# Two-layer mLSTM, sparse attention and SwiGLU trunk: three LayerNorms taken token tile by token tile, with fewer products of constants ahead of the transposes

## The diff under test

The products of constants ahead of the transposes become 0 and 1 (first norm; tile 0, tile 1), 3 and 4 (second), 1 and 0 (third, where 4 more stand between the router's logits of tile 0 and the transposes of tile 1). The output projection finishes tile 0 ahead of tile 1's third chunk, and its transposes come earlier. The first norm of each layer uses `norm_by_tile`, and `layer_norm` goes. In layer 0 the first gate's products run tile by tile, with tile 1's transposes between the two tiles. ScalarE and VectorE make one dense or expert weight chunk less ahead of the norm, and make it within the norm instead.

```diff
@@ x_transposes (TensorE)
                         if of_tile and t:
                             of_tile(0)
-                        keep_clock((12, 0 if of_tile else 4)[t], filler)
+                            keep_clock(4, 2)
+                        keep_clock(((0, 1), (3, 4), (1, 0))[stage - 1][t], filler)
                         pe.wait_ge(x_ready, (stage - 1) * T + t + 1)
@@ output projection (TensorE)
+                at_transposes(1)
                 pe.wait_ge(xs_lo, XS_MIX[l] + 3)
                 pe.wait_ge(lo_ok, run.count(3))
                 for c in range(2):
                     projected(0, 2, c)
-                at_transposes(1)
-                for c in range(2):
-                    i = projected(1, 2, c)
-                i.then_inc(w_read, 1)
                 pe.wait_ge(xs_lo, XS_MIX[l] + 4)
                 pe.wait_ge(lo_ok, run.count(4))
                 for c in range(2):
                     projected(0, 3, c).then_inc(op_mm[l], 1)
                 for c in range(2):
+                    i = projected(1, 2, c)
+                i.then_inc(w_read, 1)
+                for c in range(2):
                     i = projected(1, 3, c)
...
-                x_transposes(2 * l + 1, logits if l else None)
+                if l:
+                    x_transposes(3, logits)
+                else:
+                    x_transposes(1, tiles=(0,))
@@ units (TensorE), for the dense gate of unit 0
+                def first_gates(chunks):
+                    for t in range(tiles):
+                        if t:
+                            x_transposes(1, tiles=(t,), filler=3)
+                        for n, i in enumerate(chunks):
+                            pe.wait_ge(lo_ok, run.count(i + 1))
+                            pe.wait_ge(xs_lo, XS_DENSE + 2 * t + n + 1)
+                            r = product(bank[t][:, 0:w], run, i, lambda kk: x_of(t, 4 * n + kk), run.shapes[i][0],
+                                        slice(0, w), n == 0, n == len(chunks) - 1)
+                            if t == T - 1:
+                                r.then_inc(w_read, 1)
@@ attention (ScalarE)
-                for i in range(2):
-                    split_hi(turn_run(0) if l else dense_run(), i)
-                norm_rsqrt(l, 0)
+                split_hi(turn_run(0) if l else dense_run(), 0)
+
+                def of_tile(t):
+                    rsqrt_start(l, 2 + t, mv[:, t, 1:2], rs[:, t:t + 1])
+                    if t == 0:
+                        split_hi(turn_run(0) if l else dense_run(), 1)
+                        if l == 0:
+                            split_hi(dense_run(), 2)
+
                 if l == 0:
-                    x_evacuate(1)
+                    x_evacuate(1, ahead=of_tile)
                 else:
                     for t in range(T):
+                        of_tile(t)
                         act.wait_ge(x_ready, 2 * T + t + 1)
@@ dense (ScalarE): the first two chunks' units start at chunk 3
-                        if i + 2 < last:
+                        if done <= i + 2 < last:
@@ attention (VectorE)
-                layer_norm(l, 0, x_tok, residual)
+                def low_parts(t):
+                    x_lo(XS_DENSE, groups=(2 * t, 2 * t + 1))
+                    if t == 0:
+                        split_lo(dense_run(), 1)
+
+                norm_by_tile(l, 0, residual, None if l else low_parts)
                 if l:
                     split_lo(turn_run(0), 1)
@@ dense (VectorE)
-                x_lo(XS_DENSE)
                 run = dense_run()
-                split_lo(run, 1)
```

More of the change, by code:

```diff
@@ L874, in last_downs @@
                                 r.then_inc(tile0_mm, 1)
+                def first_gates(chunks):
[9 more added lines that the diff above has]
+                                r.then_inc(w_read, 1)
                 for part, u, chunks in stops:
                     w = width(u)
+                    if part == "gate" and tiles == T and u == 0:
+                        first_gates(chunks)
+                        continue
                     if part == "down" and tiles == T and u >= n_units - 2:
@@ L905, in units @@
                             else:
-                                if tiles == T and part == "gate" and u == 0:
-                                    pe.wait_ge(xs_lo, XS_DENSE + 2 * t + n + 1)
                                 r = product(bank[(0 if part == "gate" else 2) + t][:, 0:w], run, i,
@@ L1068, in rsqrt_start @@
                 fn(r, r, ACT.Exp, scale=-0.5).then_inc(rs_ok[l], 1)
-            def norm_rsqrt(l, which):
-                for t in range(T):
-                    rsqrt_start(l, 2 + T * which + t, mv[:, t, 1:2], rs[:, t:t + 1])
             def split_hi(run, i):
@@ L1212, in attention, with units @@
                         copy(xg[:, t, 0, :], x_tok[:, t, :]).then_inc(xg_hi, 1)
-            def units(run, stops, base, n_units, tiles, width, last, second_gate=None, last_up=None):
+            def units(run, stops, base, n_units, tiles, width, last, second_gate=None, last_up=None, done=2):
                 def hidden(u):
@@ L1243, in dense @@
                 silu_tables()
-                units(run, dense_stops(), 0, len(DENSE), T, lambda u: DENSE[u][1], N_DENSE)
+                units(run, dense_stops(), 0, len(DENSE), T, lambda u: DENSE[u][1], N_DENSE, done=3)
                 exp_ln_tables()
@@ L1329, in rsqrt_finish @@
                 link(stt(r, b, 1.5, r, ALU.add, ALU.mult))
[L1331 to L1350, removed]
             def norm_by_tile(l, which, residual, of_tile):
```

## The program it belongs to

```python
def layer_norm(x, g, b):
    mu = jnp.mean(xf, -1, keepdims=True)
    var = jnp.mean(jnp.square(xf - mu), -1, keepdims=True)
    return (xf - mu) * lax.rsqrt(var + LN_EPS) * g + b

for l in range(DEPTH):                                   # DEPTH = 2
    proj = x @ w_in[l]
    ...                                                  # mLSTM heads and sparse attention
    mix = jnp.concatenate([ml_out, at_out], -1) @ w_out[l]
    x = layer_norm(ALPHA * x + mix, ln1_g[l], ln1_b[l])
    if l % 2 == 0:
        ffn = swiglu(x, ffn_w_gate[j], ffn_w_up[j], ffn_w_down[j])        # width 2816
    else:
        ffn = moe_ffn(x, w_router, b_router, w_gate, w_up, w_down)         # top 2 of 8, width 3584
    x = layer_norm(ALPHA * x + ffn, ln2_g[l], ln2_b[l])
```

## Baseline

| | before |
|---|---|
| time, median of 3 | 1511.02 us (1510.69 to 1512.79) |
| the profiled execution's own time | 1511.83 us |
| its span | 1510.0 us |
| PE busy | 1483.2 us (98%) |
| PEld (weight loads, beside PE) | 1229.0 us (81%) |
| DVE busy | 1205.0 us (80%) |
| ACT busy | 929.4 us (62%) |
| mean granted TensorE clock | 0.995 |
| HBM traffic | 284 GB/s over the span |
| chain that ended last | PE 93%, DVE 4%, issue 2% |

### One profiled run, no edit

One profiled execution on the slowest core, in us unless ns is written; L12 is line 12 of the kernel. 1 busy time (PEld: TensorE's weight loads), 2 busy tenths in 40 slices (PEclk: granted clock), 3 DMA queues, 4 the chain that ended last, 5 costly groups with the idle time before them and its releaser, 6 DMA issues.

```text
span 1510.0 us, 18872 instructions
## 1 busy us (share of the span) xinstructions
PE 1483.2 (98%) x7113; PEld 1229.0 (81%) x7113; DVE 1205.0 (80%) x1191; ACT 929.4 (62%) x777; POOL 22.7 (2%) x27
## 2 busy tenths in 40 slices
PE   9999999999999999999999999999999999999995
PEld 8868888888868888888878888888888888888884
DVE  4985644546885898998888899889899889889887
ACT  5443444334533477767767777777777777777773
POOL 1010000000010000000000000000000000000000
PEclk9999999999999999999999999999999999999998
DMA  9533555535333399999999999999999999999991
GB/s 340 182 122 107 196 188 182 190 117 195 112 110 142 138 350 369 368 358 374 338 342 372 367 358 370 373 328 350 367 369 361 369 345 338 381 369 360 374 365 67
DMA packets 171745, 430.47 MB, mean 285 GB/s; under 512 B 6752, under 2 KB 23264, under 8 KB 155392
## 3 DMA queue, kind: packets, MB, share of 16 engines
q1 hardware_dynamic: 170688, 423.29, 77.9%
q0 software_dynamic: 960, 5.86, 1.1%
HBM read 428.08 MB, written 1.05 MB: 284 GB/s over the span
## 4 chain that ended last, share of the span: by engine, by line
PE 93%; DVE 4%; issue 2%; ACT 0%; DMA 0%; SPq 0%; DVEq 0%; ACTq 0%
PE bank L561 25%; PE bank L563 25%; PE bank L562 25%; PE bank L548 4%; PE bank L857 2%; PE bank L517 2%; PE bank L596 1%; PE bank L597 1%; PE bank L949 1%; PE bank L598 1%; PE bank L962 1%; PE bank L721 1%; DVE work L1772 1%; DVE split L1377 1%; DMA ring<-w_in 0%
## 5 line engine op out<-in xcount | busy, mean ns | idle before, releaser
L1377 DVE TENSOR_TENSOR split<-ring,split 128x2048 fp32r<-128x2048 f32 (+1 forms) x397 | 900.5, 2274 | 210.3 <-ACT split L1081 209.9
L1081 ACT CAST split<-ring 128x2048 fp32r<-128x2048 f32 (+1 forms) x397 | 753.5, 1899 | 245.8 <-PE bank L563 236.2
L561 PE MATMUL bank<-split,xs 128*128 128x512 f32 (+3 forms) x1248 | 485.6, 389 | 7.9 <-DVE hs L1655 4.1
L563 PE MATMUL bank<-split,xs 128*128 128x512 f32 (+3 forms) x1248 | 478.0, 383 | 0.0
L562 PE MATMUL bank<-split,xs 128*128 128x512 f32 (+3 forms) x1248 | 477.2, 382 | 0.0
L561 PEld LDWEIGHTS bank<-split,xs 128*128 128x128 f32 x1248 | 235.8, 189 | 53.1 <-issue 6.8
L563 PEld LDWEIGHTS bank<-split,xs 128*128 128x128 f32 x1248 | 235.1, 188 | 44.8
L562 PEld LDWEIGHTS bank<-split,xs 128*128 128x128 f32 x1248 | 235.5, 189 | 41.6
L561 PE MATMUL bank<-split,hs 128*128 128x512 f32 x536 | 209.5, 391 | 0.0
L563 PE MATMUL bank<-split,hs 128*128 128x512 f32 x536 | 208.6, 389 | 0.0
L562 PE MATMUL bank<-split,hs 128*128 128x512 f32 x536 | 208.6, 389 | 0.0
(11 more groups left out here) (212 smaller groups left out, 916.1 us busy)
## 6 DMA issues: line engine op xcount, KB each, us to landing
ring<-moe_gate SPq DMA_DIRECT2D x112, 1024.0 KB, 7.0
ring<-moe_up SPq DMA_DIRECT2D x112, 1024.0 KB, 7.2
ring<-moe_down SPq DMA_DIRECT2D x112, 1024.0 KB, 6.9
ring<-w_in SPq DMA_DIRECT2D x16, 1024.0 KB, 9.0
ring<-ffn_gate SPq DMA_DIRECT2D x11, 1024.0 KB, 5.1
ring<-ffn_up SPq DMA_DIRECT2D x11, 1024.0 KB, 5.1
ring<-ffn_down SPq DMA_DIRECT2D x11, 1024.0 KB, 5.0
ring<-w_out SPq DMA_DIRECT2D x8, 1024.0 KB, 4.8
```

Of the source, the lines that this page charges most:

```text
L561: mm(o, ah, hi[:, kk, cols], start=first and kk == 0, stop=False)
L563: r = mm(o, al, hi[:, kk, cols], start=False, stop=last and kk == k - 1)
L1081: copy(run.parts(i)[0], run.raw(i)[:, 0:k * n].rearrange("p (k n) -> p k n", k=k)).then_inc(hi_ok, 1)
L1377: tt(lo, run.raw(i)[:, 0:k * n].rearrange("p (k n) -> p k n", k=k), hi.bitcast(F32), ALU.subtract).then_inc(lo_ok, 1)
```

## Expected

TensorE was taken to bound the kernel, with 93% of the chain that ended last. Three norm terms of 2.6, 2.5 and 1.9 us summed to 7.0 us, 1504.0; it took 1504.4 us, range 1502.0 to 1508.0, since some waits would not close exactly.

## Timing with the edit

The edit hardly moved the run time (+0.28%).

The kernel after took 1516.35 us, the median of 8 runs (1513.25 to 1519.04), against 1511.78 us before (8 runs, 1509.91 to 1513.68): a ratio of 1.0028 with a 95% interval of 1.0019 to 1.0036. The change made the kernel slower by 0.28%, 4.6 us, where 7 us less were forecast.

The account below looks back on a forecast made before the run.

Parts of the forecast that it names:

- three terms: At the three norms ahead of the expert stage: gains of 2.6, 2.5 and 1.9 us, summing to 7.0 us.
- First norm: First residual starts near 139.7 instead of 142.60, gate near 150.1 instead of 155.50, its second tile ends near 163.8: 2.6 us gained.
- Second norm: With three products of constants, transposes start near 346.9, low parts near 349.4, and all that follows comes 2.5 us earlier.
- Third norm: Tile 0's transposes move from 494.74 to 490.4, tile 1's only from 499.10 to 497.1: 1.9 us gained.
- The step that failed: Expert stage: products follow with hardly a gap, so whatever a norm gives up ahead comes off the end; sum 7.0 us.
- The way to the other side: First gate: new gaps lower the clock, its 48 products take twice 10.9 us, ending near 1515; slower given 0.04.
- the granted clock of the kernel before: TensorE's granted clock in the kernel before, claimed to be 1.00 from 145 to 513.
- new gaps of 2.5 us: New idle gaps of about 2.5 us on TensorE, near 147.6 and 347.9, replace constants.
- the gap of 1.13 us: Gap at the second norm of the kernel before, said not to have lowered the clock.
- 0.89 for faster: Whole kernel: chance 0.89 that the change makes it faster, beside 0.07 for the same and 0.04 for slower.

## Looking back

### Why the prediction was wrong

**The main cause.** The kernel became slower because the change took 121 instructions out of TensorE's program ahead of the loop over the experts, and so moved the loop against the blocks in which TensorE fetches its program (one packet of 16 KB for every 256 instructions in the trace). At each of the loop's two jumps back TensorE then idled 2.4 us and once more 1.1 to 2.3 us, instead of 0.95 us once, and in the profiled execution the clock fell as well: 9.8 us lost in the trace, against 6.2 us that the three norms had gained by then. With 121 waits that were already met put ahead of the loop, which bring it back to its old place, the changed kernel took 1506.37 us instead of 1516.35. With 135 of them, which bring the loop of the kernel before to the place that it has in the changed one, that one took 1521.05 us instead of 1511.93. With 256, one whole block, the changed kernel took 1516.31 us, as without.

**The norms, step by step.** The forecast was 7.0 us from three terms, and they were nearly right.

- First norm, 2.6 us forecast from tile-by-tile work and an earlier first residual: 1.3 us in the changed kernel. The order of the work came out as described (TensorE waits for VectorE's low parts, which stand behind the second tile's statistics). TensorE's gap of 2.13 us ahead of the gate was followed by the lower clock for some seven matmuls. With four products of constants in the gap the term was 2.8 us, and it was also 2.8 us in an execution where the clock stayed up behind a gap of 2.09 us without them.
- Second norm, 2.5 us forecast for three products of constants in place of twelve ahead of the transposes: 2.6 us. TensorE's wait for the low parts grew to 2.19 us and did not lower the clock.
- Third norm, 1.9 us forecast from earlier transposes of both tiles: 2.3 us, since the second tile's transposes came 0.4 us sooner than reckoned.

**The step that failed.** The prediction said that in the expert stage the products follow each other with hardly a gap, so that whatever a norm gives up ahead of it comes off the end. It counted the removed constants as time only, and put at nothing, without a reason, what their removal does to the jumps of the loop behind them; that missing term is the 9.8 us. The constants are instructions too, and here the number of instructions ahead of the loop set what each jump back cost. The trace of before already had the sign: the same idle time of 0.95 us, put down to "issue", at both jumps, the longest within the expert stage but for one at its very end. Read as the cost of a fetch at a jump, it would have called for the question what becomes of it when the loop moves.

**The way to the other side.** The prediction named the clock as the strongest way to a slower kernel, with the first gate's 48 products all at the lower level and 1515 us. The clock did fall at the first norm, but it came back after some seven matmuls and cost about 1.5 us, not 10.9. That the measured time lies near 1515 is no merit of that step: the cause was another.

The prediction also said that the granted clock of the kernel before was 1.00 from 145 to 513 us. That was a mean, rounded. Within that time stands a gap of 2.36 us, and behind it a stretch of some 3 us at the lower level. The kernel before, first a row of its timeline and then windows (window, its length, PE busy, granted clock, DMA share, GB/s):

```profile
321.25 0.58 PE L561 MATMUL bank<-split,xs 128*128 128x256 f32 x1 [2.36 <-DVE hs L1655]
```

```profile
318.00:321.00 3.00, 0.89 (x8) 1.00 0.66 233
321.00:324.00 3.00, 2.75 (x13) 0.52 0.02 5
324.00:327.00 3.00, 3.00 (x25) 0.91 0.40 99
```

This was the row to judge new gaps of 2.5 us by, and not the gap of 1.13 us that the prediction went by. It cost 1.4 us against an execution in which the clock stayed up there, so it bore out a small loss, and not a gate run at the lower level throughout.

**The chances.** 0.89 for faster rested on time that was truly saved: with the loop where it was, the changed kernel is faster, 0.9966 of before (0.9950 to 0.9981), and with four products of constants put back at the first norm as well it took 1504.45 us. That is 5.6 and 7.5 us less than before, of 7.0 forecast. What was missing was a chance for what the removal does to the rest of the program.

**Blocks and jumps.** The Trainium skill, in Runtime: NRT & Kernel Launch, section Instruction fetch mechanics, says that instructions are refilled in 16 KiB blocks of 256, and that a taken branch whose target isn't held forces a fetch of the target's block before execution goes on. The trace agrees: a 16 KB packet for every 256 instructions, and one or two at each jump. The cost of a jump here was 0.9 to 1.3 us of idle TensorE at one place of the loop and 3.5 to 4.7 us at another.

What stays open is which of the two ends of the loop does how much: moving its start moves its end as well, and no run parted them. Nor was it tried whether other places are better than that of before. That a missing block is what ends each gap is read from the times of the packets; the runs show the place, and leave the mechanism argued. Gaps and lower clock can be told apart by the traces: the gaps are 6.3 us of the 9.8 us and the clock most of the rest. In the profiled execution of the changed kernel with 256 waits the gaps came with the clock at its full level, and the two jumps then lost 7.0 us of lead; so the gaps alone take about what the norms gain (6.2 us in the changed kernel, 7.7 us in this execution), and the lower clock, where it comes, makes the kernel slower than before.

### What to carry to other kernels

When instructions are added or taken away ahead of a loop, look at the loop's jumps back in the trace as well as at the place of the change: idle time marked "issue", also in the middle of a product, is the sign, and so is idle time put down to an engine that had been done for microseconds (3.5 us here). Before a change is judged, put its loop back to the old place with instructions that do nothing in a stretch where the engine has work in hand; here that turned 0.28% slower into 0.34% faster. And where constants keep an engine busy, take away only those that run past the end of the wait: four put back in a wait of 2.1 us went with 1.9 us less.

### What the runs showed of the hardware

- A jump of TensorE took 3.8 to 4.2 us by its record when one block was fetched, and 5.2 to 5.3 us when two were fetched side by side; their packets then took 1.2 to 2.6 us each instead of 0.9 to 1.5. Matmuls issued ahead of it covered the first 3.2 us (the last of them ended at 758.69 before, 754.27 after, where the jumps began at 755.46 and 751.04).
- In the three kernels with the loop at the place of the changed one, TensorE stood still again 20 instructions behind each jump, for 1.1 to 2.3 us, most likely for the next block. At the first jump of the changed kernel the packet of the next block began at 758.72, had come at 759.70, and the next matmul started at 761.06.
- 256 waits on semaphores already counted up, one between every few matmuls of 512 columns, cost no time that the runs could show (1516.31 with them against 1516.35 without); with 135 the products up to the first jump started within 0.3 us of those without.
- Gaps of nearly the same length lowered the clock in some executions and not in others: 2.13 us at the first norm did in two, 2.09 us did not in a third, and 2.19 us at the second norm did in none of four. The gap of 2.36 us near 319 us did in four of the six kernels' profiled executions; it cost the kernel before 1.4 us against one where it did not.
- The loss at a jump back, against the kernel before at its own place: 5.5, 4.3 and 4.5 us where the clock fell there, 3.8, 3.2 and 3.5 us where it stayed at its full level.
